# A decoder step on one core: the next pair's scores placed ahead of this pair's value products in sample attention, loads through two queues and the weight ring

### What does this kernel compute?

```python
def nsa_sample(u, past_cmp, past_slc, win_buf, ...):
    q, cmp_new, slc_new, win_new, gate = nsa_project(u, q_pos, ...)
    kcmp, vcmp = nsa_compress(concat([past_cmp, cmp_new]), pe, w1, w2, g_kc)
    sel_k, sel_v = sel_blocks(concat([past_slc, slc_new]))
    win_all = concat([win_buf, win_new])
    o = nsa_core(q, q_pos, kcmp, vcmp, sel_k, sel_v, win_all[:, :, 0], win_all[:, :, 1], w_pos, gate)
    return o @ w_out, cmp_new, slc_new, win_all[:, T:]

def nsa_core(...):
    p_cmp = softmax(q . kcmp);   o_cmp = p_cmp . vcmp
    sel = top_k(score from p_cmp summed over the group, 16)      # 16 of 17 blocks of 64
    o_slc = softmax(qr . keys of the chosen blocks) . values
    o_win = softmax(qr . window keys) . window values
    return o_cmp * g0 + o_slc * g1 + o_win * g2
```

### Which lines change?

1. In sample attention the compressed and window scores of pair `bp + 1`, with their softmaxes, stand ahead of the page value products of pair `bp`; its page scores stand right behind them.
2. The sync queue and the GpSimd queue share the loads. Sequence 2 and the window of sequence 3 are loaded into the weight ring (`aside`) during prompt attention. The first 8 weight quarters of the tail, loaded during the projection before, are loaded when pair 1 is finished.
3. The copy of the window cache (`win_out` from `win`) is issued in the compression phase.
4. The preparing phase is reordered over its engines: the root of the key norms is taken early, the clearing of `qb` and `qbr` goes to GpSimd, and some small steps are joined.

```diff
 def load_pair(ch, sp, n_, dst, pt, bp):
...
+def load_sequence(ch, eng, n_, dst, pt, b, landed):
+    load_window(ch, eng, n_, dst[:, NPG:, :], b, landed[0])
+    load_pages(ch, eng, n_, dst, pt, b, 0, landed[1])
+    load_pages(ch, eng, n_, dst, pt, b, 4, landed[2])
...
# projection
-                    load_quarter(ch, sp, first + t + SLOTS)
+                    if t + SLOTS <= 20:
+                        load_quarter(ch, sp, first + t + SLOTS)
...
# compression
+                for b in range(DB):
+                    sp.dma_start(dram[f"win_out{n_}"][b, 0:WIN - DT, :], dram[f"win{n_}"][b, DT:WIN, :]).then_inc(ch.win_moved, 16)
                 sp.wait_ge(s["rotated"], NORMED)
...
# preparing phase
+                @s["block"].gpsimd
+                def _(gp):
+                    for dst in (qb, qbr):
+                        gp.memset(dst[:, :, :, :, :], 0.0).then_inc(s["cleared"], 1)
...
                 def _(act):
                     for hp in range(2):
                         act.activation(ksq[:, hp, :], cmpT[:, hp, :], ACT.Square).then_inc(s["squared"], 1)
-                    for n in range(8):
+                    for br in range(2):
+                        act.activation(knew[:, br, :, :], kv[:, 4 + 4 * br:6 + 4 * br, SEQ:N], ACT.Copy).then_inc(s["moved"], 1)
+                    for hp in range(2):
+                        act.wait_ge(s["meaned"], hp + 1)
+                        act.activation(ksq[:, hp, :], ksq[:, hp, :], ACT.Sqrt).then_inc(s["rooted"], 1)
+                    act.wait_ge(s["rep_done"], 1)
+                    act.activation(vrep[:, :], ch.bank[5][:, 0:2 * P], ACT.Copy).then_inc(s["rep_c"], 1)
+                    for n in range(5):
                         act.wait_ge(s["turned"], n + 1)
...
-                    act.wait_ge(s["meaned"], 2)
-                    for hp in range(2):
-                        act.activation(ksq[:, hp, :], ksq[:, hp, :], ACT.Sqrt).then_inc(s["rooted"], 1)
...
# prompt attention
                     load_pair(ch, sp, n_, raw[0], pt, 0)
+                    win, first, last = ch.pair_loaded[1]
+                    for b, dst in ((2, aside[:, NPG:NT, :]), (3, aside[:, NT:, :])):
+                        load_window(ch, sp, n_, dst, b, win)
+                    load_pages(ch, sp, n_, aside, pt, 2, 0, first)
+                    load_pages(ch, sp, n_, aside, pt, 2, 4, last)
...
# sample attention
-                    load_pair(ch, sp, n_, raw[1], pt, 1)
-                    for bp in range(2, DB // 2):
-                        sp.wait_ge(s["pv_done"], bp - 1)
-                        load_pair(ch, sp, n_, raw[bp % 2], pt, bp)
+                    load_pages(ch, sp, n_, raw[1][:, 1, :, :], pt, 3, 0, ch.pair_loaded[1][1])
+                    load_pages(ch, sp, n_, raw[1][:, 1, :, :], pt, 3, 4, ch.pair_loaded[1][2])
+                    sp.wait_ge(s["pv_done"], 1)
+                    load_sequence(ch, sp, n_, raw[0][:, 0, :, :], pt, 4, ch.pair_loaded[0])
+                    sp.wait_ge(s["pv_done"], 2)
+                    for j in range(SLOTS):
+                        load_quarter(ch, sp, tail_first + j)
+
+                @s["block"].gpsimd
+                def _(gp):
+                    load_sequence(ch, gp, n_, raw[1][:, 0, :, :], pt, 6, ch.pair_pool_loaded[1])
+                    gp.wait_ge(s["pv_done"], 1)
+                    load_sequence(ch, gp, n_, raw[0][:, 1, :, :], pt, 5, ch.pair_pool_loaded[0])
+                    gp.wait_ge(s["pv_done"], 2)
+                    load_sequence(ch, gp, n_, raw[1][:, 1, :, :], pt, 7, ch.pair_pool_loaded[1])
...
+                    first_scores(0)
+                    page_scores(0)
+                    for bp in range(DB // 2):
+                        pe.wait_ge(s["exp_done"], 3 * bp + 2)
+                        turn(bp, 0)
+                        if bp:
+                            pe.wait_ge(s["combined"], bp)
+                            turn_out(bp - 1)
+                        pe.wait_ge(s["pt_copied"], 4 * bp + 1)
+                        for t in range(NPG, NT):
...
+                        for j in range(1, 4):
...
+                            turn(bp, j)
+                        if bp + 1 < DB // 2:
+                            first_scores(bp + 1)
                         for t in range(NPG):
...
                         mm.then_inc(s["pv_done"], 1)
+                        if bp + 1 < DB // 2:
+                            page_scores(bp + 1)
...
# sample attention, VectorE
+                    first_softmax(0)
+                    for bp in range(DB // 2):
+                        page_softmax(bp)
                         dve.wait_ge(s["exp_done"], 3 * bp + 3)
                         step(dve.reciprocal(hs[:, 10:12], hs[:, 7:9]))
                         step(dve.tensor_tensor(hs[:, 10:12], hs[:, 10:12], grow[:, bp, 1:3], ALU.mult))
+                        if bp + 1 < DB // 2:
+                            first_softmax(bp + 1)
                         dve.wait_ge(s["pv_done"], bp + 1)
```

More of the change, by code:

```diff
@@ L243, in __init__ @@
         self.pair_loaded = [[ctx.enter_context(nc.semaphore(f"pair_{part}_loaded{j}")) for part in ("win", "first", "last")] for j in range(2)]
+        self.pair_pool_loaded = [[ctx.enter_context(nc.semaphore(f"pair_pool_{part}_loaded{j}")) for part in ("win", "first", "last")] for j in range(2)]
         self.w1_loaded = ctx.enter_context(nc.semaphore("w1_loaded"))
+        self.win_moved = ctx.enter_context(nc.semaphore("win_moved"))
         self.wkv_loaded = ctx.enter_context(nc.semaphore("wkv_loaded"))
@@ L1810, in cut, with load_window, load_pages @@
     return ap.rearrange(f"p ({' '.join(names)}) -> p {' '.join(names)}", **dict(zip(names, shape)))
+def load_window(ch, sp, n_, dst, b, landed):
+    sp.dma_start(dst, ch.dram[f"winT{n_}"][b]).then_inc(landed, 16)
+def load_pages(ch, sp, n_, dst, pt, b, j0, landed):
+    for j in range(j0, j0 + 4):
+        page = sp.value_load(pt[0:1, b * NPG + j:b * NPG + j + 1], min_val=0, max_val=79)
+        sp.dma_start(dst[:, j, :].unsqueeze(1), ch.dram[f"slc{n_}"][bass.ds(page, 1), :, :].rearrange("a p c -> p a c")).then_inc(landed, 16)
+def load_sequence(ch, eng, n_, dst, pt, b, landed):
+    load_window(ch, eng, n_, dst[:, NPG:, :], b, landed[0])
+    load_pages(ch, eng, n_, dst, pt, b, 0, landed[1])
+    load_pages(ch, eng, n_, dst, pt, b, 4, landed[2])
 def load_pair(ch, sp, n_, dst, pt, bp):
-    win, first, last = ch.pair_loaded[bp % 2]
+    win, first, last = ch.pair_loaded[0]
     for b2 in range(2):
-        sp.dma_start(dst[:, b2, NPG:, :], ch.dram[f"winT{n_}"][2 * bp + b2]).then_inc(win, 16)
-    for half, landed in enumerate((first, last)):
+        load_window(ch, sp, n_, dst[:, b2, NPG:, :], 2 * bp + b2, win)
+    for j0, landed in ((0, first), (4, last)):
         for b2 in range(2):
[L1820 to L1823, removed]
+            load_pages(ch, sp, n_, dst[:, b2, :, :], pt, 2 * bp + b2, j0, landed)
 def load_cmp(ch, sp, n_, xp, pt, c, first=0, last=CPG):
@@ L1838, in nsa_mixer @@
     first = FIRST[f"nsa_in{i}"]
+    tail_first = first + 21
     nsa_before = ch.nsa_done
@@ L2131, in nsa_mixer @@
         raw = [sb("raw", [P, 2, NT, 4 * P]), cut(shared, 0, 2, NT, 4 * P)]
+        aside = ch.ring[:, :, :].rearrange("p s (a c) -> p (s a) c", a=2)
         grow = sb("grow", [P, DB // 2, 3])
@@ L2136, in nsa_mixer @@
             B = NBLK
-            with Phase(nc, "dve built squared summed meaned rooted gates_t gates_c turned copied vcp_done vcp_c rep_done rows_done") as s:
+            turn_bank = (6, 7, 0, 1, 2, 3, 6, 7)
+            with Phase(nc, "dve cleared squared summed meaned rooted gates_t gates_c turned copied moved vcp_done vcp_c rep_done rep_c rows_done") as s:
+                @s["block"].gpsimd
+                def _(gp):
+                    for dst in (qb, qbr):
+                        gp.memset(dst[:, :, :, :, :], 0.0).then_inc(s["cleared"], 1)
                 @s["block"].tensor
@@ L2146, in _ @@
                     for hp in range(2):
-                        mm = pe.matmul(ch.bank[1 + hp][:, 0:B], ch.c("headsum"), ksq[:, hp, :], start=True, stop=True)
-                    mm.then_inc(s["summed"], 1)
+                        pe.matmul(ch.bank[1 + hp][:, 0:B], ch.c("headsum"), ksq[:, hp, :], start=True, stop=True).then_inc(s["summed"], 1)
                     for hp in range(2):
@@ L2151, in _, with past @@
                     mm.then_inc(s["vcp_done"], 1)
-                    pe.wait_ge(s["gates_c"], 1)
+                    def past(n):
+                        for j in range(4):
+                            b, hp = 2 * n + j // 2, j % 2
+                            mm = pe.transpose(ch.bank[turn_bank[n]][0:NCS, j * P:(j + 1) * P], cmpT[:, 2 + hp, b * NCS:(b + 1) * NCS], ch.c("ident"))
+                        mm.then_inc(s["turned"], 1)
+                    past(0)
+                    past(1)
+                    pe.wait_ge(s["gates_c"], 2)
                     for bp in range(DB // 2):
```

(118 more changed lines are left out.)

83 lines of the change are left out of this document (21 added, 62 removed).

### Where does the old version spend its time?

The page is one execution under the profiler, slowest core; times in us unless marked ns, Lnnn a source line. Parts: engine busy times, 40 slices in busy tenths (PEclk is TensorE's granted clock), DMA queues, the critical chain, the costliest instruction groups (busy, mean ns, idle before and its releaser), DMA issues. The chain is left out here.

```text
span 2664.7 us, 44716 instructions
## 1 busy us (share of the span) xinstructions
PE 2287.9 (86%) x17640; PEld 2069.1 (78%) x17640; DVE 1396.1 (52%) x2531; ACT 1051.6 (39%) x1909; POOL 106.8 (4%) x108
## 2 busy tenths in 40 slices
PE   6899888999696778699997944699979897879998
PEld 5787546999694777499997944599979685549998
DVE  3253635654567632576454464765463344536645
ACT  3330635543354211165435412555343213535533
POOL 0000300000000000100000040100000000300000
PEclk8999898999798877699998977799999997989999
DMA  6632673555241000155543400445435533655452
GB/s 242 209 99 71 222 266 128 166 166 165 69 157 64 6 2 6 64 170 163 164 158 119 149 17 32 147 159 166 163 102 198 176 122 111 222 203 167 165 166 82
DMA packets 109408, 361.10 MB, mean 136 GB/s; under 512 B 12820, under 2 KB 13716, under 8 KB 105748
## 3 DMA queue, kind: packets, MB, share of 16 engines
q1 hardware_dynamic: 106900, 354.08, 39.8%
q10 hardware_dynamic: 2304, 4.20, 0.4%
HBM read 346.27 MB, written 28.61 MB: 141 GB/s over the span
## 5 line engine op out<-in xcount | busy, mean ns | idle before, releaser
L306 PE MATMUL bank<-uh,parts 128*128 128x288 f32 x1856 | 554.4, 299 | 30.1 <-DVE ul L360 30.1
L598 DVE TENSOR_TENSOR parts<-ring,parts 128x1024 fp32r<-128x1024 f32 x328 | 400.8, 1224 | 338.1 <-ACT parts L528 338.1
L307 PE MATMUL bank<-ul,parts 128*128 128x288 f32 x1856 | 550.4, 297 | 0.0
L308 PE MATMUL bank<-uh,parts 128*128 128x288 f32 x1856 | 548.5, 296 | 0.0
L528 ACT ACTIVATE parts<-ring 128x1024 fp32r<-128x1024 f32 x328 | 345.8, 1058 | 493.5 <-issue 241.8
L306 PE MATMUL bank<-hidden_high,parts 128*128 128x288 f32 x1280 | 382.8, 299 | 36.0 <-DVE hidden_low L652 36.0
L307 PE MATMUL bank<-hidden_low,parts 128*128 128x288 f32 x1280 | 380.8, 298 | 0.0
L308 PE MATMUL bank<-hidden_high,parts 128*128 128x288 f32 x1280 | 379.4, 296 | 0.0
L306 PEld LDWEIGHTS bank<-uh,parts 128*128 128x128 f32 x1856 | 350.7, 189 | 31.9 <-DVE ul L360 31.5
L308 PEld LDWEIGHTS bank<-uh,parts 128*128 128x128 f32 x1856 | 352.4, 190 | 0.0
L307 PEld LDWEIGHTS bank<-ul,parts 128*128 128x128 f32 x1856 | 351.3, 189 | 0.4
(11 more groups left out here) (529 smaller groups left out, 3365.7 us busy)
## 6 DMA issues: line engine op xcount, KB each, us to landing
ring<-in_wts SPq DMA_DIRECT2D x428, 512.0 KB, 3.5
xp<-in_cmp SPq DMA_DIRECT2D x112, 256.0 KB, 3.0
raw<-in_slc SPq DMA_DIRECT2D x64, 256.0 KB, 3.9
shared<-in_slc SPq DMA_DIRECT2D x64, 256.0 KB, 3.8
out_win_out<-in_win SPq DMA_DIRECT2D x16, 1016.0 KB
raw<-in_winT SPq DMA_DIRECT2D x8, 1024.0 KB, 7.4
shared<-in_winT SPq DMA_DIRECT2D x8, 1024.0 KB, 6.6
w<-in_w SPq DMA_DIRECT2D x2, 2048.0 KB, 8.3
```

The lines of the kernel that those rows point to most:

```text
L306: pe.matmul(out, wh, src_h(k), start=(start and k == 0), stop=False)
L307: pe.matmul(out, wh, src_l(k), start=False, stop=False)
L308: mm = pe.matmul(out, wl, src_h(k), start=False, stop=(stop and k == 7))
L598: dve.tensor_tensor(parts[:, n % NHIGH, 1, :], ring(ch, first + n), parts[:, n % NHIGH, 0, :].bitcast(F32), ALU.subtract).then_inc(s["spli ...
```

### What were the times without the change?

| | before |
|---|---|
| median time of 3 runs | 2666.81 us |
| the profiled execution's own time | 2666.5 us |
| its span | 2664.7 us |
| mean granted TensorE clock | 0.914 |
| TensorE busy | 2287.9 us (86%) |
| VectorE busy | 1396.1 us (52%) |
| ScalarE busy | 1051.6 us (39%) |
| GpSimd busy | 106.8 us (4%) |

### Did it help?

The kernel now needs 1.0% less time.

The changed kernel takes 2639.31 us, the median of 4 runs (2636.32 to 2641.18), beside 2666.57 us for the kernel before on the same chip. The ratio is 0.9898, with a 95% interval from 0.9883 to 0.9914. The profiled execution took 2641.18 us, and its span is 2639.4 us.

The account below looks back on a forecast made before the run. The prediction took the kernel as a chain of barrier-closed phases, bound by the length of three in each of two sparse layers. Preparing 4.5 plus sample 8.5 us, times two, gave 26 us off: 2641 us, between 2627 and 2655.

Parts of the forecast that it names:

- The preparing phase: Preparing phase of each sparse layer: key-norm root first, small VectorE steps joined, three copies to VectorE; 4 to 5 us off.
- The steady pair: Sample attention: a pair waiting for no data takes 15 us for 16.7; two to three such gains make 5 us.
- The late pages: Sample attention: two queues and the ring remove most waiting for pages, 4 us per phase; last pairs' data need about 20 us each.
- The other side: Sample attention: GpSimd page issue costs 3 us, not 1.07; phases some 18 us longer, about 2676 us; slower had chance 0.05.

### Why the time fell by 27 us, and where the prediction was right and wrong

The prediction was 2641 us, between 2627 and 2655, and 2639.31 us was measured, a ratio of 0.9898. The forecast rested on 26 us from the preparing and sample phases. These phases and prompt attention gave 23.7 us in the traces, whose spans differ by 25.3, and the medians by 27.3. Three terms were off, and they cancel in part: the preparing phases gave more than was said, the sample phases less, and prompt attention, which the sum left out, took some back. So that the total came within 2 us is partly luck.

**The main cause.** Two things give nearly all of it. The preparing phase fell from 21 to 15 us in each of the two layers, because the root of the key norms no longer waits behind eight copies on ScalarE: in layer 0 it starts 2.6 us into the phase for 15.0 before. With this alone the kernel took 2650.71 us for 2663.69 (ratio 0.9948). The other is the loads of sample attention. With two queues issuing them and part of them placed ahead of time in the weight ring, but with the old order of the work, the kernel (in which the window copy was early too) took 2644.86 us (0.9925), and the two sample phases were 10.0 us shorter in sum than with the new preparing phase alone (77.5 us each on average, then 72.6). The new order on top of it took 3.0 us more off the two sample phases. That is 1.5 us in each, while layer 3's sample phase differed by 2.1 us between two traces in which its code was the same, so the order's share isn't shown clear of this spread. The whole times, each known to some 5 us against the kernel before, can't divide the saving more finely.

**The preparing phase.** I said 4 to 5 us in each layer, since reciprocal, product, masks and copies would still follow the root. The mechanism was right, and the gain is 5.9 us.

**The steady pair.** I said that a pair that waits for no data would take 15 us for 16.7. In the trace such a pair takes 14.5 us. The step that failed is what I made of it: two to three such gains were to make 5 us in each layer, and the order brought about 1.5 us in each. In layer 0, beside the old order with the same loads, pairs 1 and 3 of the four (0 to 3) are 3.1 and 5.2 us faster, but the first pair pays for its neighbour's window scores: it takes 18.9 us, beside 15.5 us. And pair 2 now comes so early that its pages aren't there: TensorE waits 5.1 us for them in layer 0 and 4.5 us in layer 3, for the most part at a granted clock of 0.50, and is 3.3 us slower in layer 0. With the old order and the same loads there is no such wait. Where the loads stayed on one queue the new order was worth nothing: 2654.28 us (0.9957), beside 2650.71 us (0.9948) for the preparing phase alone, with waits of 1.6, 3.9 and 3.2 us for pages in three pairs.

**The late pages.** I said that two queues and the ring take most of the waiting away, 4 us in each layer, while data for the last pairs must move within about 20 us. The loads were worth 5.0 us in each layer, and the second half of the sentence was the limit that then showed. While pair 2's pages land, the 16 DMA engines show a share of 1.00 to 1.05 and move 391 to 415 GB/s. Holding back the 4 MB of weights that are issued just behind them left the time the same (0.9907) and the wait in layer 0 at 5.2 us, while the load of the last sequence kept the engines full. Holding back that load too cut the wait to 3.4 us and left the engines nearly idle, at 44 GB/s, for some time afterwards; the two sample phases grew by 9.7 us, and the kernel took 2655.18 us (0.9960). So the order in which these bytes are asked for can move the wait between pairs, and among the orders tried none was better than the change's. The remaining wait is set mostly by the bytes of the pair itself: 6.3 MB at 400 GB/s take 15.7 us of the 21.7 us from the end of pair 0 to the last scores of pair 2, and with the other loads held back it was still 19.8 us. Whether another distribution, such as more of pair 2 loaded during prompt attention, would remove it wasn't tried.

The Trainium skill, "DMA: Bandwidth & Descriptors", section "Issuing engines are not separate DMA queues", says that DMAs started by several engines run on the same 16 DMA engines and that this only saves the sequencer's issue time. This trace agrees: two queues issue sixteen pages in 9 us for 17.23 us, and the engines are then full. The section calls the issue time usually small beside the DMA itself. Here a page is issued every 1.07 us on one queue, while its 256 KB take 0.66 us of full engines at 400 GB/s, so the measurement decides: the issue time was the larger. It set when the late pages of the kernel before arrived. The sync queue's issue of the last pair's pages, and TensorE's last scores of that pair, before:

```profile
385.82 17.31 SPq L1823 DMA_DIRECT2D shared<-in_slc  x16
...
405.86 1.94 PE L2499 MATMUL bank<-shared,qbr 128*32 128x512 f32 x8 [1.31 <-DMA shared<-in_slc]
```

These scores start 2.7 us after the last page was issued, where in the changed kernel the waiting scores start 11.7 us after.

**Prompt attention.** I left it out of the sum, and it grew by 0.7 and 2.1 us. It also grew by 1.6 and 1.1 us with the new preparing phase alone, and by 0.7 and 2.1 us with that and the new order, and in both kernels the window copy and the loads are those of before. So neither the early window copy nor the additional loads are needed to explain it. What the rows show in their place is the granted clock. Stretches of the kernel before, in prompt attention of layer 3, which begins at 2242.2:

```profile
2256.00:2259.00 3.00, 2.92 (x15) 2.08 (x16) 1.81 (x13) 2.01 (x10) 1.78 (x4) 0.50 0.84 264
2259.00:2262.00 3.00, 3.00 (x29) 2.01 (x29) 2.16 (x17) 2.42 (x10) 1.18 (x2) 0.91 0.82 233
```

The changed kernel, where the phase begins at 2222.4:

```profile
2240.00:2243.00 3.00, 3.00 (x20) 2.22 (x19) 0.96 (x4) 1.63 (x8) 1.18 (x2) 0.50 0.86 264
2243.00:2246.00 3.00, 3.00 (x22) 2.12 (x20) 1.66 (x12) 2.03 (x9) 1.18 (x2) 0.58 0.92 358
```

TensorE enters the phase at a clock of 0.50 (1.2 GHz) in both. It came back to 1.00 (2.4 GHz) some 17 us after the phase began before, and some 23 us after it began in the changed kernel, so more of the same work ran at half speed. In layer 0 the same distances are about 17 and 20 us, and the loss is 0.7 us. With the new preparing phase alone they are about 23 and 20 us in layers 0 and 3, and the losses 1.6 and 1.1 us. This was read from the traces, not tested.

**The other side.** I gave 5 in 100 to slower, through an issue of 3 us for each page on GpSimd. It issued one every 1.15 us.

### What carries over to other kernels?

When transfers lie behind one issuing queue, reckon the issue time of each transfer beside its bytes. Where the first was larger, as here, a second queue together with loads placed earlier paid, and reordering the compute without them paid nothing. After it, add up the bytes that must land in the span of the compute, since a faster consumer meets the next limit, here full DMA engines, and holding one load back for another can leave the engines idle later. And on a phase that ends in a barrier, look for a short step with a long successor that is queued behind copies on another engine; moving it first was worth 6 us each time.

### What did the runs show of the hardware?

- The 16 DMA engines moved 391 to 415 GB/s at a share of 1.00 to 1.05, into one core that ran alone. With one queue issuing, in the kernel with the new preparing phase alone, they moved 322 GB/s at a share of 0.93 over the windows and pages of a pair (344 to 358 us), and 244 GB/s at a share of 0.83 where only pages were being issued (352 to 360 us), so a high share didn't mean full bandwidth there. The Trainium skill, "Perfetto Trace Analysis", section "Roofline", puts the ceiling of a single core at about 435 GB/s for its 16 engines. The loads above stay below it and agree; in prompt attention of the kernel before, where the copy within device memory runs too, the profile shows 472 GB/s at a share of 1.25 for 3 us (300 to 303 us), and what it counts there is open.
- GpSimd issued a 256 KB page through a page number every 1.15 us, close to the 1.07 us of the sync queue, and in the changed kernel its pages landed 8 to 10 us (median) after their issue while the engines were full.
- A copy of 8 MB within device memory, issued while the compression phase runs, cost it nothing that can be seen: in the traces with it the next phase begins between 256.50 and 258.89 us, and in those without it between 256.75 and 258.51.
- Behind a phase shortened by 6 us TensorE's granted clock rose from 0.50 to 1.00 later in the next one, by about 3 us in layer 0 and 6 us in layer 3 of the changed kernel, and the next phase was 0.7 and 2.1 us longer.
